# Halo scores in four column groups, and two maps interleaved over two row groups

### What does this kernel compute?

```python
# a: differential attention, 4 heads x 2 maps of depth 64, bias by distance
logits = einsum('bhmqd,bhmkd->bhmqk', q, k) * scale
p = softmax(where(causal, logits + bias, -inf))
p = p[:, :, 0] - lam * p[:, :, 1]
ya = rms_norm(einsum('bhqk,bhkd->bhqd', p, v), subln_g) * (1 - lambda_init)
# b: latent attention, 8 heads, depth 64 + 32 rotary
logits = (q_nope @ k_nope + q_pe @ k_pe) * scale
yb = softmax(where(causal, logits, -inf)) @ v
# c: window of 128 with sinks, 8 heads (not touched here)
merged = sigmoid(ga) * (ya @ p_a) + sigmoid(gb) * (yb @ p_b) + sigmoid(gc) * (yc @ p_c)
x = x + merged @ w_o
x = x + conv_ffn(rms_norm(x, ln_ffn_g))   # a convolution over tokens t-2, t-1, t
```

### Which lines change?

The packed halo queries get 32 columns per head, zero where no query stands. Each head's halo scores go to PSUM partitions 32h to 32h+31, a column group of their own, and no longer accumulate over heads. The loops are turned, so that the four heads follow one another for each 512 keys. Everything behind it (bias, maximum, exponential, sum, mix) works on 128 partitions instead of 16 or 8. The pattern columns that pick the halo rows are loaded in the new layout by twelve small DMAs of ScalarE's queue; the halo's mask is loaded to 128 partitions; the band of the bias comes in four DMAs instead of eight.

For the own rows of branch a, the two maps (partitions 0 to 63 and 64 to 127 of queries and keys) alternate for each 512 keys, and both wait for the later exponential of the last head. In the second half of branch b the halo scores come ahead of the scores of heads 0 and 1; before, those came behind the halo scores of heads 2 and 3.

```diff
-        qah = sb("qah", [P, 96])
+        qah = sb("qah", [P, 132])
-        qbh = sb("qbh", [B_QD, 48])
+        qbh = sb("qbh", [B_QD, 132])
...
                 def scores(n):
-                    for m in maps:
-                        slot = m if per == 2 else n % 2
-                        if n > 0 if per == 2 else n > 1:
-                            pe.wait_ge(s("x_probs"), first + (2 * n - 1 + m if per == 2 else n - 1))
-                        for c in range(0, S, 512):
+                    if n > 2 - per:
+                        pe.wait_ge(s("x_probs"), first + (2 * n if per == 2 else n - 1))
+                    for c in range(0, S, 512):
+                        for m in maps:
+                            slot = m if per == 2 else n % 2
                             ins = mm(ps[0][:, slot * S + c:slot * S + c + 512], q(n, m), k(n, m, c), True, True)
-                        ins.then_inc(s("x_scores"), 1)
+                            if c:
+                                ins.then_inc(s("x_scores"), 1)
...
+                if name == "b":
+                    for n in range(2):
+                        keys_ready(n)
                 if between:
                     for n in range(3 - per):
-                        if name == "b":
-                            keys_ready(n)
                         scores(n)
                     between()
-                for h in range(4):
-                    if name == "b":
-                        keys_ready(h)
-                    for c in range(0, S, 512):
-                        ins = mm(ps[1][0:rows, c:c + 512], halo_q(h), k_rows(h, c), h == 0, h == 3)
-                    if h == 3:
-                        ins.then_inc(s("x_h_scores"), 1)
-                    if not between and h >= 2:
-                        scores(h - 2)
+                for c in range(0, S, 512):
+                    for h in range(4):
+                        ins = mm(ps[1][32 * h:32 * h + 32, c:c + 512], halo_q(h), k_rows(h, c), True, True)
+                ins.then_inc(s("x_h_scores"), 1)
+                if not between:
+                    for n in range(2):
+                        scores(n)
...
                 for b in range(TT):
-                    ins = mm(ps[1][:, 1024 + b * cols:1024 + (b + 1) * cols], probs_h[0:rows, b * P:(b + 1) * P],
-                             mix[0:rows, 0:cols], b == 0, True)
+                    ins = mm(ps[1][:, 1024 + b * cols:1024 + (b + 1) * cols], probs_h[:, b * P:(b + 1) * P],
+                             mix[:, 0:cols], b == 0, True)
...
+            for h in range(4):
+                for at, col, n, rows in ((0, "pat_a", 8, 4), (8, "m0", 2, 4), (10, "pat_b", 8, 2)):
+                    act.dma_start(pat_h[32 * h:32 * h + rows, at:at + n],
+                                  t["const"][rows * h:rows * (h + 1), CONST[col][0]:CONST[col][0] + n]).then_inc(s("c_late_in"), 16)
...
-            act.dma_start(pmix[0:16, 1, :], t["h_mask"]).then_inc(s("mask_in"), 16)
-            for r in range(2 * A_HEADS):
-                act.dma_start(h_bias[2 * r:2 * r + 2, 768:896],
-                              bass.AP(tvec.tensor, r // 2 * 384 + P, [[1, 2], [1, P]])).then_inc(s("mask_in"), 16)
+            act.dma_start(pmix[:, 1, :], bass.AP(t["h_mask"].tensor, 0, [[0, 8], [S, 16], [1, S]])).then_inc(s("mask_in"), 16)
+            for h in range(A_HEADS):
+                act.dma_start(h_bias[32 * h:32 * h + 32, 768:896],
+                              bass.AP(tvec.tensor, h * 384 + P, [[0, 16], [1, 2], [1, P]])).then_inc(s("mask_in"), 16)
...
-                sc = ps[1][0:rows, 0:S]
-                step(V.tensor_tensor_reduce(out=sc, in0=sc, in1=h_bias[0:rows], scale=1.0, scalar=-3.0e38, op0=ALU.add,
-                                            op1=ALU.max, accum_out=att[0:rows, 35:36]))
+                sc = ps[1][:, 0:S]
+                step(V.tensor_tensor_reduce(out=sc, in0=sc, in1=h_bias[:], scale=1.0, scalar=-3.0e38, op0=ALU.add,
+                                            op1=ALU.max, accum_out=att[:, 35:36]))
```

More of the change, by code:

```diff
@@ L201, in layer @@
         irregular = sb("irregular", [1, 1], I32)
-        mix = sb("mix", [16, 16])
+        mix = sb("mix", [P, 16])
+        pat_h = sb("pat_h", [P, 18])
+        far_h = sb("far_h", [P, 1])
         st = ExitStack()
@@ L218, in layer @@
         bias_a = sb("bias_a", [P, A_HEADS, S], F32, st)
-        h_bias = sb("h_bias", [16, S], F32, st)
-        probs_h = sb("probs_h", [16, S], F32, st)
+        h_bias = sb("h_bias", [P, S], F32, st)
+        probs_h = sb("probs_h", [P, S], F32, st)
         mask = sb("mask", [P, S], F32, st)
@@ L465, in _ @@
                 make_steps(stp[0:16], tab[0:16, 160:192])
-                any_head(h_bias[:], rel[0:16], tab[0:16, 160:161], stp[0:16], scr[0:16])
-                then(G.tensor_tensor(h_bias[:], h_bias[:], pmix[0:16, 1, :], ALU.add))
+                any_head(probs_h[0:16], rel[0:16], tab[0:16, 160:161], stp[0:16], scr[0:16])
+                then(G.tensor_tensor(probs_h[0:16], probs_h[0:16], pmix[0:16, 1, :], ALU.add))
+                for h in range(A_HEADS):
+                    pool.dma_start(h_bias[32 * h:32 * h + 4, :], probs_h[4 * h:4 * h + 4, :]).then_inc(s("any_in"), 16)
+                pool.wait_ge(s("any_in"), 128)
             pool.sem_inc(s("bias_a_final"), 1)
@@ L653, in _ @@
             for b in range(2):
-                ins = mm(ps[1][:, 1024 + b * 16:1024 + (b + 1) * 16], probs_ch[:, b * P:(b + 1) * P], mix[:], b == 0,
+                ins = mm(ps[1][:, 1024 + b * 16:1024 + (b + 1) * 16], probs_ch[:, b * P:(b + 1) * P], mix[0:16], b == 0,
                          True)
@@ L741, in _, with attend @@
             every = range(TT)
-            def attend(name, n0, maps, q, k, values_of, halo_q, rows, cols, k_rows, between=None):
+            def attend(name, n0, maps, q, k, values_of, halo_q, cols, k_rows, between=None):
                 per = len(maps)
@@ L846, in _ @@
                    lambda n, b: va[n // 2][:, b, (n % 2) * P:(n % 2 + 1) * P],
-                   lambda h: qah[:, h * 16:(h + 1) * 16], 16, 8,
+                   lambda h: qah[:, h * 32:(h + 1) * 32], 8,
                    lambda h, c: ka[:, h, c:c + 512], turned_a)
@@ L879, in _ @@
                        lambda n, b: lat_tok[:, b, :],
-                       lambda h: qbh[:, h * 8:(h + 1) * 8], 8, 8,
+                       lambda h: qbh[:, h * 32:(h + 1) * 32], 8,
                        lambda h, c: kb[:, h, c:c + 512], None if half else project_a)
@@ L1150, in _ @@
                 act.dma_start(w_ukv[:, pair, :], t["units"][UNIT_OF["ukv", pair]][:, 0:256]).then_inc(s("ukv_in"), 16)
-            act.wait_ge(s("mask_in"), 16 * (3 + 2 * A_HEADS))
+            act.wait_ge(s("mask_in"), 16 * (3 + A_HEADS))
             for h in range(A_HEADS):
@@ L1155, in _, with attend @@
             ins.then_inc(s("bias_a_ready"), 1)
-            def attend(name, n0, maps, rows):
+            def attend(name, n0, maps):
                 per = len(maps)
@@ L1196, in attend @@
                     act.wait_ge(s("x_hT"), halo)
-                A.activation(probs_h[0:rows, :], ps[1][0:rows, 0:S], ACT.Exp, bias=att[0:rows, 32:33],
-                             accum_out=att[0:rows, 33:34]).then_inc(s("x_h_probs"), 1)
+                A.activation(probs_h[:], ps[1][:, 0:S], ACT.Exp, bias=att[:, 32:33],
+                             accum_out=att[:, 33:34]).then_inc(s("x_h_probs"), 1)
                 act.wait_ge(s("x_hT"), halo + 1)
@@ L1212, in attend @@
                 out(3)
-            attend("a", 0, (0, 1), 16)
+            attend("a", 0, (0, 1))
             act.wait_ge(s("x_out"), 4)
@@ L1220, in _ @@
                 if half == 0:
-                    act.dma_start(h_bias[0:8, :], t["h_mask"][0:8]).then_inc(s("b_mask_in"), 16)
+                    act.dma_start(h_bias[:], bass.AP(t["h_mask"].tensor, 0, [[0, 8], [S, 16], [1, S]])).then_inc(s("b_mask_in"), 16)
                 for pair in range(2):
@@ L1230, in _ @@
                                  scale=sm("g_bk", 0, B_QD)).then_inc(s("b_k_act"), 1)
-                attend("b", 4 + 4 * half, (0,), 8)
+                attend("b", 4 + 4 * half, (0,))
             act.wait_ge(s("x_uv"), B_HEADS)
@@ L1368, in rotate @@
                 step(V.tensor_tensor(x2_, x2_, t0, ALU.add))
+            V.memset(pat_h[:], 0.0)
             dve.wait_ge(s("pos_in"), 16)
@@ L1471, in _ @@
                 step(V.tensor_tensor(limit, limit, inv_size, ALU.mult))
-            step(V.tensor_tensor(lam[0:16, 7:8], cn("m1", 0, 16), neg_share[0:16], ALU.mult))
-            step(V.scalar_tensor_tensor(lam[0:16, 7:8], cn("m0", 0, 16), inv_size[0:16], lam[0:16, 7:8],
-                                        ALU.mult, ALU.add))
+            for h in range(A_HEADS):
+                V.tensor_copy(far_h[32 * h:32 * h + 32, :], sm("far", 32 * h, 32 * h + 32)[:, h:h + 1])
             gate(1)
@@ L1489, in _ @@
             gate(3)
```

(38 more changed lines are left out.)

### What did one profiled run look like?

The page is one execution under the profiler, slowest core; times in us unless marked ns, Lnnn a source line. Parts: engine busy times, 40 slices in busy tenths (PEclk is TensorE's granted clock), DMA queues, the critical chain, the costliest instruction groups (busy, mean ns, idle before and its releaser), DMA issues.

```text
span 637.1 us, 8966 instructions; the slowest of 8 cores (621.7 to 637.1 us)
## 1 busy us (share of the span) xinstructions
PE 532.9 (84%) x3610; PEld 467.6 (73%) x3610; DVE 300.6 (47%) x736; ACT 188.7 (30%) x335; POOL 36.8 (6%) x30
## 2 busy tenths in 40 slices
PE   1658857898997999999787578867898899999995
PEld 0658647787997899998146544664488899999994
DVE  1257654631763754501374673443532444455554
ACT  0152235132334112110344120431330244444352
POOL 0051000002003021110000000000000000000000
PEclk9979887999898999999678879797897888889898
DMA  7698412556106020211300004000009999999200
GB/s 221 208 251 285 139 35 86 185 169 218 61 26 207 1 67 1 67 34 30 110 1 0 3 0 132 2 1 0 0 20 316 332 332 336 326 342 374 101 2 34
DMA packets 25621, 80.52 MB, mean 126 GB/s; under 512 B 2564, under 2 KB 6992, under 8 KB 25064
## 3 DMA queue, kind: packets, MB, share of 16 engines
q1 hardware_dynamic: 20496, 74.84, 35.0%
q10 hardware_dynamic: 5080, 5.08, 3.5%
HBM read 79.37 MB, written 0.54 MB: 125 GB/s over the span
## 4 chain that ended last, share of the span: by engine, by line
PE 71%; DVE 13%; DMA 8%; ACT 3%; issue 3%; ACTq 1%; DVEq 0%
PE ps L485 68%; DMA raw<-in_units 5%; PE ps L494 4%; DMA h_own<-in_xT 3%; DVE ps L1752 1%; DMA probs<-in_pos_row 1%; ACT probs_c L1012 1%; ACTq L1142 0%; DVE pmix L1771 0%; DVE rs L1495 0%; DVE att L1576 0%; DVE stat L1847 0%; DVE pmix L1855 0%; DVE ps L1786 0%; DVE ps L1575 0%
## 5 line engine op out<-in xcount | busy, mean ns | idle before, releaser
L485 PE MATMUL ps<-w_hi,hT 128*128 128x256 f32 (+1 forms) x688 | 128.5, 288 | 4.1 <-DVE rs L1499 2.5
L485 PEld LDWEIGHTS ps<-w_hi,hT 128*128 128x128 f32 x688 | 109.8, 195 | 5.2 <-DVE rs L1499 3.4
L485 PE MATMUL ps<-w_lo,hT 128*128 128x256 f32 (+1 forms) x344 | 98.3, 286 | 0.0
L485 PE MATMUL ps<-h_own,raw 128*128 128x130 f32 x544 | 71.9, 296 | 21.6 <-DVE h_own L1386 10.1
L485 PEld LDWEIGHTS ps<-h_own,raw 128*128 128x128 f32 x544 | 69.8, 210 | 23.3 <-DVE h_own L1386 10.2
L485 PEld LDWEIGHTS ps<-w_lo,hT 128*128 128x128 f32 x344 | 67.4, 196 | 0.0
L485 PEld LDWEIGHTS ps<-hf,raw_y 128*128 128x128 f32 x384 | 49.7, 210 | 2.9 <-issue 2.2
L485 PE MATMUL ps<-hf,raw_y 128*128 128x130 f32 x384 | 50.0, 295 | 2.0 <-DVE hf L1888 2.0
L485 PE MATMUL ps<-w_hi,aT 128*128 128x512 f32 x88 | 35.3, 447 | 3.2 <-DVE aT L1901 3.2
L363 POOL TENSOR_TENSOR w_lo<-raw,w_hi 128x1024 fp32r<-128x1024 f32 (+1 forms) x10 | 21.9, 2203 | 200.8 <-ACT w_hi L933 200.8
L485 PEld LDWEIGHTS ps<-hf,raw_x 128*128 128x128 f32 x224 | 28.8, 206 | 0.6
(11 more groups left out here) (322 smaller groups left out, 837.4 us busy)
## 6 DMA issues: line engine op xcount, KB each, us to landing
raw<-in_units SPq DMA_DIRECT2D x66, 512.0 KB, 4.7
raw_y<-in_units SPq DMA_DIRECT2D x39, 512.0 KB, 17.9
raw_x<-in_units SPq DMA_DIRECT2D x25, 512.0 KB, 19.1
xs<-in_xT SPq DMA_DIRECT2D x4, 1024.0 KB, 15.8
wide<-tvec ACTq DMA_DIRECT2D x1, 1024.0 KB, 18.0
raw<-in_units SPq DMA_DIRECT2D x2, 384.0 KB, 3.6
raw<-in_units SPq DMA_DIRECT2D x2, 320.0 KB, 3.7
h_own<-in_xT ACTq DMA_DIRECT2D x1, 520.0 KB, 17.2
```

What stands on the lines that cost most here:

```text
L485: return pe.matmul(o, a, b, start=start, stop=stop, skip_group_check=True)
```

### How fast was the old version?

| what | value |
|---|---|
| median of 3 runs | 637.91 us (636.87 to 656.05) |
| the profiled execution | 638.97 us, span of its slowest core 637.1 us |
| spans of the eight cores | 621.7 to 637.1 us |
| mean granted clock of TensorE, die 0 / die 1 | 0.897 / 0.895 |
| TensorE busy | 532.9 us, 84% |
| VectorE busy | 300.6 us, 47% |
| ScalarE busy | 188.7 us, 30% |
| chain that ended last | TensorE 71%, VectorE 13%, DMA 8%, ScalarE 3% |

### Did it help?

The kernel now needs 0.68% more time.

| | before | changed |
|---|---|---|
| median | 640.36 us (20 runs) | 645.52 us (20 runs) |
| ratio to before | | 1.0068, interval 1.0043 to 1.0093 |
| the profiled execution | 638.97 us, span 637.1 us | 639.72 us, span 637.9 us |
| mean granted clock, die 0 / die 1 | 0.897 / 0.895 | 0.890 / 0.881 |

0.68% of 640.36 us is 4.4 us. The changed kernel's profiled execution is the fastest of its twenty, so its span says nothing of the loss; the stages inside show where time went and where it came back.

What follows compares the result with a forecast made beforehand. The prediction took TensorE as the bound, 84% busy with 71% of the chain that ended last. Its terms, -4.9 - 4 - 1 + 1 + 1 = -7.9 us, gave 630 us, 625 to 637 in 8 of 10 cases.

Steps and rivals of the forecast that it cites:

- Column groups: Halo scores, first half of branch b: four overlapping column groups leave four steps of sixteen, some 2 us instead of 7.03.
- The gain in branch b: First half: 4.9 us off, VectorE's maximum waiting for the halo; second half: 4 us, with three maxima in a row.
- The twelve small loads: Ahead of ScalarE's first activation: 6 us or so, mostly inside its waits for x; counted as 1 us slower.
- The larger mask load: Mask loads: their larger size is offset by four fewer issues, so nothing in the sum.
- Branch a: Branch a's halo: at most 1.8 us gained, 1 counted, as both maps now wait for the later exponential.
- The interleaved maps: Own rows of branch a: no gain, maps overlap already; where they start apart, first map's maximum up to 2 us later.
- Colder clock behind the shorter halos: TensorE behind the shorter halo: longer idle may leave more work at half clock, 1 us slower.

### Why was the prediction wrong?

The forecast was 630 us, 7.9 us faster; measured was a ratio of 1.0068, 4.4 us slower. What it said of TensorE in branch b was right. Two of its steps on the additions failed: that ScalarE's waits for x would hide most of the twelve small loads, and that four fewer issues would offset the larger mask load.

- **Column groups.** It took the four heads' halo scores to overlap, sixteen passes in about 2 us. They take 1.92 us instead of 7.03. The Trainium skill, "TensorE: Matmul & The Clock Gate", "Part 3: Packing small matmuls — row/col tiling", has three column tiles at 2.38 times the rate; the trace agrees in kind, with four at 3.7 times (7.03 / 1.92), in float32.
- **The gain in branch b.** It gave 4.9 and 4 us. The stages from halo to halo probabilities went from 10.39 to 5.35 and from 12.84 to 8.52 us: 5.0 and 4.3 us, and every run with column groups repeats them to 0.01 us.
- **The twelve small loads: mis-sized, 1 us where they cost 3.8.** Added alone to the kernel before they gave a ratio of 1.0060 (1.0022 to 1.0099). They delayed ScalarE's first activation on x by 6.3 us in the mean (35.8 against 29.5 us, in four kernels with the loads there and four without), and the prediction let its waits for x absorb five of its six. Its rows came from the slowest core alone, which has that slack; not all have it. Before, x came late on core 3, the slowest, and not on core 1, and four of the eight cores looked like core 1. ScalarE's first activations in the timeline of the kernel before, core 3 and then core 1:

```profile
30.25 2.19 ACT L977 ACTIVATE hT<-xs,small 128x1024 fp32r<-128x1024 f32 x2 [6.41 <-issue]
...
41.12 2.19 ACT L977 ACTIVATE hT<-xs,small 128x1024 fp32r<-128x1024 f32 x2 [1.32 <-DMA xs<-in_xT]
...
50.38 2.19 ACT L977 ACTIVATE hT<-xs,small 128x1024 fp32r<-128x1024 f32 x2 [4.43 <-DMA xs<-in_xT]
```

```profile
33.17 2.19 ACT L977 ACTIVATE hT<-xs,small 128x1024 fp32r<-128x1024 f32 x2 [11.73 <-issue]
...
42.63 2.17 ACT L977 ACTIVATE hT<-xs,small 128x1024 fp32r<-128x1024 f32 x2
...
48.02 2.17 ACT L977 ACTIVATE hT<-xs,small 128x1024 fp32r<-128x1024 f32 x2
```

- **The larger mask load: taken as offset by four fewer issues, in truth a whole term of its own.** The halo's mask went from 64 KB to 512 KB, read as 8 repeats of 16 rows, in front of a load that the bias waits for. The stretch just ahead of branch a's halo grew from 6.15 to 9.96 us. With this load alone added to the kernel before it was 9.46 us and the ratio 1.0135 (1.0065 to 1.0205). Its price in the stretch is mostly its shape: read in 64 repeats of two rows instead of 8 of sixteen, the same bytes left the stretch at 6.84 us, and at 6.28 in the changed kernel (timed on another chip than the 9.46; the two shapes also read different rows of the source, which no run separates). The Trainium skill, "DMA: Bandwidth & Descriptors", section "Why a DMA increments its semaphore by 16 and not by 1", says that a DMA runs on the largest number of engines, up to 16, that divides the sizes of the slowest dimension on both sides, so on 8 here and on 16 in the other shape. The rates agree with that (187 and 195 GB/s against 297 behind the issue of the last load), but the mean busy share of the sixteen engines (0.94 and 0.89 against 0.85) shows no idle half.
- **Both keys awaited in branch b: not in the sum at all.** The first scores now wait for VectorE's half of the keys too. Between branch a's norm and b's first halo this costs 1 to 2 us: 36.1 to 36.2 us in the three kernels with the old order and the old halo, 37.1 to 37.8 in the four with the new order, 35.2 with the new halo and the old order.
- **Branch a: 1 us was forecast, nothing came.** From its halo to the halo's probabilities it took 12.52 us before and 12.55 after. The halo's matmuls took 6 us less, but VectorE's own maxima stand behind GpSimd's release either way. What the prediction hoped for did come on VectorE, whose maximum over the halo started 2.8 us after its first own one instead of 4.6 (core 3). TensorE lost it again: it idled 5.17 us until the second map's exponential and came back at half clock, so that the next eight passes took 3.70 us instead of 1.99, with the halo's probabilities queued behind them. With the maps in the old order the first map started sooner, yet the stretch was the same 12.49 us.
- **The interleaved maps** were forecast to give nothing, and with the old order put back the ratio was 1.0036 (0.9990 to 1.0082) against 1.0068.
- **Colder clock behind the shorter halos**: 1 us forecast. The stage behind b's second halo grew by 1.2 us, but it did by 1.0 in the run with the three additions and no column groups too, so the size of this term is not shown. The clock did fall: the mean grant over the cores, in undisturbed executions on one chip, was 0.895 for the kernel before, 0.884 with the additions alone, 0.886 with the column groups and the additions off the path (two executions), and 0.876 with both and the maps in the old order. So both halves of the change lower it, and the gains and losses below, being whole times, have that in them.

**The main cause.** The preparation of the data costs more than the array gains. The three additions (twelve small loads, larger mask load, wait for both keys), put alone on the kernel before with its halo scores untouched, made it 11.8 us slower (ratio 1.0183, 1.0139 to 1.0226). The column groups give 9.3 us in branch b (5.0 + 4.3). The difference is 2.5 us on the slow side, and from -0.4 to 5.2 us by the interval of the additions (8.9 to 14.5 us), which holds the 4.4 us measured. With the additions taken off the path as far as they could be, the two undisturbed executions took 631.48 and 633.18 us, where those of the kernel before took 640.80 to 645.72. So what failed is not the step on the array but the price of preparing data for it: the sum had 1 us for loads and mask, where the runs show 3.8 us for the loads and 3.3 us or more for the mask.

The mean span of the eight cores scatters less than the slowest one, and by it the terms add up. In undisturbed executions, each beside the kernel before on the same chip, the loads alone cost 4.0 us and the mask alone 5.3 (standard errors 0.7); with 1.6 for the keys, from the stages, that is 10.9 us. The three together cost 10.9 us (0.6). With the column groups on top and the maps in the old order the kernel was 1.3 us slower (0.8), so the groups gave 9.6 us, beside the 9.3 of the stages.

What stays open: the size of the mask's price on the slowest core, whose time counts. It is 3.3 us by the stage against the profile of the kernel before, 4.1 against a kernel with the small load profiled on the same chip, 5.3 by the mean of the cores and 8.6 by the timed ratio (4.1 to 13.0). Open too is what the better shape of that load is worth from end to end: in the changed kernel it gave a ratio of 1.0052 (0.9975 to 1.0129).

### What carries over to other kernels?

Price a layout change by its preparation too: every small load stands in the issuing engine's own stream (here 0.35 to 0.8 us each), so put it on a queue and at a time with nothing behind it. Look for slack on all cores, not on the slowest alone, as that one may be the one that has it. And try more than one shape for a load that repeats its source: here 64 repeats of two rows held up the loads behind it less than 8 of sixteen.

### What did the runs show of the hardware that was not expected?

- Two 64-row matmul streams overlap even when the program issues one wholly ahead of the other: eight passes in 1.99 us with the maps in either order, at full clock. In the old order, with the first map ready ahead of the second, the second map's first pass started at 327.26 us, ahead of the first map's third and fourth (327.28 and 328.14 us), which the program issues before it.
- A repeat count of 8 instead of 64 in the source of a 512 KB load held back the loads queued behind it: the last one came into use 8.7 us after its issue instead of 5.8.
- Twelve loads of at most four rows of 32 bytes held ScalarE for 4.2 to 9.9 us, by core and run; eight small loads of another kind, the same in both kernels, took 2.67 to 4.76 us on the cores of the changed kernel and 2.97 to 7.38 us on those of the kernel before. A load's issue is no constant.
- Halo scores that took 6 us less moved nothing in branch a: TensorE idled 5.17 us behind them, and its next eight passes took 3.70 us at half clock instead of 1.99.
